# A hybrid decoder step: the samples' rows move into the ninth RWKV tile, and the rope key's projection runs two token pieces side by side

### What does this kernel compute?

```python
z = x @ lp['w_in']
u_a, g_a, u_b, g_b, c_q, c_kv, k_r, g_c = jnp.split(z, SPLIT_IDX, axis=-1)
...
def step(s, inp):                       # _rwkv7_branch, one token; s is a 64x64 state per head
    r_t, w_t, k_t, v_t, kk_t, a_t = inp
    sa = jnp.einsum('bhij,bhj->bhi', s, -kk_t)
    s = s * w_t[:, :, None, :] + sa[..., None] * (kk_t * a_t)[:, :, None, :] + v_t[..., None] * k_t[:, :, None, :]
    return s, jnp.einsum('bhij,bhj->bhi', s, r_t)
...
s_fin, o = lax.scan(step, s_prev.astype(F32), xs)   # the prompt from a zero state, each sample from its own
```

### What was edited?

The samples' 64 rows become the last 64 rows of tile 8 (rows 64 to 127, beside the prompt's 16), so there are 9 tiles and not 11. Four samples now share a chunk of 32 rows, and constants for this tile alone (`tail`) mask them from each other. Tile 8 has two state steps, its prompt chunk and then all samples: the reads multiply a zero-masked copy of the factors (`flat_m`) with each sample's state, and the writes give the states of four samples side by side in 256 columns, from masked values (`um`, `vm`). In the projection the rope key's 64 columns are computed for four pieces of 276 tokens, two at a time in the two halves of the output's partitions.

```diff
+KR_G = T // 4
-RT = RT_P + NB * CH // P
+RT = RT_P
-RS0 = RT_P * P
+RS0 = RROWS - NS
+SEQ_CH = CH // TS
...
+            def rope_key(i):
...
+                for pair in range(2):
+                    for k in range(DK):
+                        for half in range(2):
+                            n = 2 * pair + half
+                            last = nc.tensor.matmul(zb[i % 2][pair][64 * half:64 * half + 64, 0:KR_G],
+                                                    z_weights(m, g)[:, k, lo:lo + Z_W[i]],
+                                                    xT[:, k, n * KR_G:(n + 1) * KR_G], start=k == 0, stop=k == DK - 1)
...
+                    for n in range(4 if name == "kr" else 0):
+                        last = nc.scalar.copy(kr[64:P, n * KR_G:(n + 1) * KR_G],
+                                              bank[n // 2][64 * (n % 2):64 * (n % 2) + 64, 0:KR_G])
...
-            return [range(C4)]
-        return [range(c, c + 1) for c in range(C4) if chunk(t, c) < NP_CH]
+        return [range(c, c + 1) for c in range(C4)] if t < LAST_T else [range(1), range(2, C4)]
...
+            def clear(t, _):
+                if t == LAST_T:
+                    pool.wait_ge(s_rkv, 3 * RT)
+                    nc.gpsimd.memset(flat_m, 0.0).then_inc(s_pl, 1)
...
+            def split_values(t, _):
+                if t == LAST_T:
...
+                    nc.gpsimd.tensor_tensor(vm[SMP], of_each(v_sb[SMP, t % 3, :]), own_rows, ALU.mult).then_inc(s_pl, 1)
...
+                if of_samples(t, k):
+                    pe.wait_ge(s_wte, t + 2)
+                    pe.wait_ge(s_u, steps_to(t) + k)
+                    for i in range(SEQ_CH):
+                        for hf in range(2):
+                            for kind in range(2):
+                                for c in range(2):
+                                    for p in range(2):
+                                        r = slice(64 * p, 64 * p + 64)
+                                        n = kind * P + hf * HD
+                                        last = nc.tensor.matmul(bank[p][rows(2 + c), n:n + HD],
+                                                                masked(kind, hf, i)[r, c * CH:(c + 1) * CH],
+                                                                s_in[r, SEQ_CH * c + i, hf, :],
+                                                                start=i == 0 and hf == 0 and kind == 0, stop=kind == 0,
+                                                                skip_group_check=True)
...
+                if of_samples(t, k):
+                    pe.wait_ge(s_pl, 2)
+                    pe.wait_ge(s_wu, RT)
+                    for c in range(2):
+                        if c == 1:
+
+                            pe.wait_ge(s_wr, NP_CH + 1)
+                        for hf in range(2):
+                            for p in range(2):
+                                out = bank[4 + hf][64 * p:64 * p + 64, c * 2 * P:(c + 1) * 2 * P]
+                                nc.tensor.matmul(out, bk[rows(2 + c), t % 3, 0, head(hf, p)],
+                                                 um[rows(2 + c), :, head(hf, p)], start=True, stop=False)
+                                last = nc.tensor.matmul(out, bk[rows(2 + c), t % 3, 1, head(hf, p)],
+                                                        vm[rows(2 + c), :, head(hf, p)], start=False, stop=True)
+                        last.then_inc(s_wr, 1)
...
+                if t == LAST_T:
+                    act.wait_ge(s_pl, 1)
+                    for hf in range(2):
+                        for kind in range(2):
+                            src = bank[6][:, hf * P:(hf + 1) * P] if kind == 0 else fm[:, t % 2, hf, P:2 * P]
+                            last = nc.scalar.copy(masked_all(kind, hf),
+                                                  src[:, SMP].rearrange("p (c i x) -> p i c x", c=2, i=SEQ_CH))
+                    last.then_inc(s_wte, 1)
...
+                if of_samples(t, k):
+                    link(last)
+                    last = nc.vector.tensor_tensor(um[SMP], of_each(flat(u)[SMP]), own_rows, ALU.mult)
```

More of the change, by code:

```diff
@@ L82 @@
 C_N = C_M8 + TP % P
+L_MI, L_MS, L_GT, L_MX = range(4)
+L_ME = 4 * P
+L_ROW = L_ME + CH
+L_TOT = L_ROW + SEQ_CH
+L_N = L_TOT + 1 + NB
 KEYS = 8
 def constants():
-    c = np.zeros((P, C_N), np.float32)
+    c = np.zeros((P, C_N + L_N), np.float32)
     i = np.arange(P)[:, None]
@@ L109, in constants @@
     row = np.arange(RROWS)
-    held = (row < TP) | ((row >= RS0) & ((row - RS0) % CH < TS))
+    held = (row < TP) | (row >= RS0)
     c[:, C_ROW:C_ROW + RT] = held.reshape(RT, P).T
@@ L115, in constants @@
     c[:, C_M8:C_N] = np.where(j <= i % (TP % P), 0.0, NEG)
+    tail = c[:, C_N:]
+    j = np.arange(P)[None, :]
+    own = np.where(i < P - NS, i // CH, P + i // TS)
+    same = own == np.where(j < P - NS, j // CH, P + j // TS)
+    for n, m in enumerate((i <= j, i < j, i > j)):
+        tail[:, n * P:(n + 1) * P] = m & same
+    in_ch = (i < P - NS) | (s // TS == d // TS)
+    tail[:, L_MX * P:L_ME] = np.concatenate([(s < d) & (s // 16 == d // 16) & in_ch, (s <= d) & in_ch,
+                                             (s < d) & in_ch, (s <= d) & in_ch], axis=1)
+    tail[:, L_ME:L_ROW] = (s // 16 < d // 16) & (i < P - NS)
+    tail[:, L_ROW:L_TOT] = s // TS == np.arange(SEQ_CH)[None, :]
+    tail[:, L_TOT:L_TOT + 1] = i < CH
+    tail[:, L_TOT + 1:] = (i - (P - NS)) // TS == np.arange(NB)[None, :]
     c[:, C_EPS] = 1e-6
@@ L158 @@
 PW_AT = 26422
+TAIL_AT = PW_AT + 2 * H_C * NOPE + 2 * H_C * P + 2 * H_C * VD
 WUKT_AT = 23095
@@ L206, in decoder @@
         m.mixed = sb("mixed", [P, DK, T])
-        m.ub = sb("ub", [P, 2, 1 + RROWS])
+        m.ub = sb("ub", [P, 2, 1 + RROWS + P])
         m.cq = sb("cq", [P, 2, T])
@@ L275, in project_block @@
     ua_s = [ua[:, b, CX + TP:].rearrange("p (s t) -> p s t", s=NB) for b in range(2)]
-    ub_s = [ub[:, b, 1 + RS0:].rearrange("p (s t) -> p s t", s=NB) for b in range(2)]
-    ub_h = [ub[:, b, RS0:RS0 + NB * CH].rearrange("p (s t) -> p s t", s=NB) for b in range(2)]
+    ub_s = [ub[:, b, 1 + RS0:1 + RROWS].rearrange("p (s t) -> p s t", s=NB) for b in range(2)]
+    ub_h = [ub[:, b, 1 + RS0 + P:1 + RROWS + P].rearrange("p (s t) -> p s t", s=NB) for b in range(2)]
     zb = [m.bank[0:3], m.bank[3:6]]
@@ L315, in _ @@
             if layer == 0:
-                sp.dma_start(const[:, :], m.consts).then_inc(m.s_const, 16)
+                sp.dma_start(const[:, :], m.consts[:, 0:C_N]).then_inc(m.s_const, 16)
                 sp.dma_start(m.pages_in[:, :], m.pages_at).then_inc(m.s_const, 16)
@@ L337, in _ @@
             sp.dma_start(rw.w2[LORA:LORA + 1], m.prow[layer, LORA:LORA + 1, 0:2, :]).then_inc(m.s_ld, 16)
-            sp.wait_ge(s_shift, 1)
+            sp.wait_ge(s_shift, 2)
             sp.dma_start(m.o_shift[layer], shend).then_inc(s_out, 16)
@@ L357, in _ @@
             pool.wait_ge(s_par, N_PAR)
+            pool.wait_ge(s_ze, Z_TILES.index("ub1") + 1)
+            nc.gpsimd.tensor_copy(ub[:, :, 1 + RROWS:], ub[:, :, RROWS - P:RROWS]).then_inc(s_shift, 1)
+            pool.wait_ge(s_shift, 1)
             for b in range(2):
                 nc.gpsimd.tensor_copy(ub_h[b][:, :, 0:1], shift[:, b, :].rearrange("p (s o) -> p s o", o=1))
-            pool.wait_ge(s_ze, Z_TILES.index("ub1") + 1)
-            for b in range(2):
                 nc.gpsimd.tensor_copy(shend[:, b, 0:1], ub[:, b, TP:TP + 1])
@@ L371, in product @@
                 lo = Z_AT[i] - Z_AT[Z_LOADS[g]]
-                rows = slice(64, P) if Z_TILES[i] == "kr" else slice(0, P)
-                return nc.tensor.matmul(zb[i % 2][n][rows, 0:G], z_weights(m, g)[:, k, lo:lo + Z_W[i]],
+                return nc.tensor.matmul(zb[i % 2][n][:, 0:G], z_weights(m, g)[:, k, lo:lo + Z_W[i]],
                                         xT[:, k, span(n)], start=k == 0, stop=k == DK - 1)
+            def rope_key(i):
+                g = max(j for j in range(N_ZL) if Z_LOADS[j] <= i)
+                lo = Z_AT[i] - Z_AT[Z_LOADS[g]]
+                for pair in range(2):
[5 more added lines that the diff above has]
+                                                    xT[:, k, n * KR_G:(n + 1) * KR_G], start=k == 0, stop=k == DK - 1)
+                return last
             for job, i in Z_JOBS:
@@ L393, in _ @@
                         pe.wait_ge(s_ze, i - 1)
-                    for n in range(NG):
+                    if Z_TILES[i] == "kr":
+                        last = rope_key(i)
+                    for n in range(NG if Z_TILES[i] != "kr" else 0):
                         for k in range(DK):
@@ L430, in _ @@
                     b = int(name[-1]) if name != "kr" else 0
-                    for n in range(NG):
+                    for n in range(4 if name == "kr" else 0):
+                        last = nc.scalar.copy(kr[64:P, n * KR_G:(n + 1) * KR_G],
+                                              bank[n // 2][64 * (n % 2):64 * (n % 2) + 64, 0:KR_G])
```

(118 more changed lines are left out.)

### What does the profiler show before the change?

One profiled execution on the slowest core, in us unless ns is written; L12 is line 12 of the kernel. 1 busy time (PEld: TensorE's weight loads), 2 busy tenths in 40 slices (PEclk: granted clock), 3 DMA queues, 4 the chain that ended last, 5 costly groups with the idle time before them and its releaser, 6 DMA issues. The chain is left out here.

```text
span 2219.4 us, 55745 instructions
## 1 busy us (share of the span) xinstructions
PE 2049.8 (92%) x24578; PEld 1330.7 (60%) x24578; DVE 1076.1 (48%) x2577; ACT 682.0 (31%) x1853; POOL 226.4 (10%) x225
## 2 busy tenths in 40 slices
PE   8999978997999999999989999789979999999997
PEld 4665667775566566754456656577754665667543
DVE  2016047674566457833320160477745664588333
ACT  1122044443455442310012220444434554423100
POOL 0000000001000024301100000000010000243022
PEclk9999989997999989999999999899979999899999
DMA  5102010000000337732111020100000003377221
GB/s 199 48 1 85 0 40 4 4 4 22 2 1 1 86 149 277 266 124 71 63 59 48 1 85 1 40 4 4 4 23 1 1 1 86 152 282 258 87 78 57
DMA packets 49843, 150.85 MB, mean 68 GB/s; under 512 B 15106, under 2 KB 19458, under 8 KB 40132
## 3 DMA queue, kind: packets, MB, share of 16 engines
q1 hardware_dynamic: 37316, 71.79, 9.7%
q0 software_dynamic: 12288, 75.51, 9.2%
HBM read 129.70 MB, written 12.86 MB: 64 GB/s over the span
## 5 line engine op out<-in xcount | busy, mean ns | idle before, releaser
L373 PE MATMUL psum<-work 128*128 128x368 f32 (+1 forms) x1632 | 515.3, 477 | 8.9 <-DMA work<-w_z 6.6
L373 PEld LDWEIGHTS psum<-work 128*128 128x128 f32 (+1 forms) x1632 | 308.1, 189 | 212.7 <-issue 26.7
L2191 PE MATMUL psum<-work,mixed 128*128 128x512 f32 (+1 forms) x576 | 252.9, 600 | 1.6 <-PEq L1863 1.6
L2191 PEld LDWEIGHTS psum<-work,mixed 128*128 128x128 f32 (+1 forms) x576 | 107.8, 188 | 140.3 <-issue 140.3
L2059 DVE STREAM_TRANSPOSE work<-work 128x1024 f32<-128x1024 f32 x128 | 150.5, 1214 | 0.4 <-issue 0.3
L1635 ACT ACTIVATE work<-psum,work 128x128 f32<-128x128 f32 (+8 forms) x130 | 97.9, 753 | 160.5 <-DVE work L1738 160.0
L1519 PE MATMUL psum<-work 96*128 96x512 f32 (+3 forms) x384 | 139.6, 498 | 3.7 <-ACT work L1635 2.1
L1803 POOL DMA_INDIRECT work<-cache_ckv,pages x64 | 60.7, 948 | 623.4 <-PE psum L1469 386.4
L1963 PE MATMUL psum<-work,ckv 128*64 128x256 f32 x1024 | 118.0, 382 | 0.7 <-ACT ckv L2018 0.7
L1519 PEld LDWEIGHTS psum<-work 96*128 96x128 f32 x384 | 68.4, 193 | 62.4 <-issue 45.8
L2239 DVE SCALAR_TENSOR_TENSOR work<-work,psum 128x512 f32<-128x512 f32 (+1 forms) x36 | 23.1, 683 | 166.2 <-PE psum L2191 166.2
(11 more groups left out here) (260 smaller groups left out, 3130.5 us busy)
## 6 DMA issues: line engine op xcount, KB each, us to landing
work<-w_z SPq DMA_DIRECT2D x4, 2560.0 KB, 11.3
work<-w_out SPq DMA_DIRECT2D x4, 2048.0 KB, 9.0
xres<-work SPq DMA_DIRECT2D x16, 512.0 KB, 2.9
work<-xT SPq DMA_DIRECT2D x4, 1104.0 KB, 8.9
work<-x_tok SPq DMA_DIRECT2D x8, 512.0 KB, 3.9
work<-xres SPq DMA_DIRECT2D x8, 512.0 KB, 4.2
work<-w_z SPq DMA_DIRECT2D x1, 2304.0 KB, 12.7
o_ckv<-ckv SPq DMA_DIRECT2D x2, 1104.0 KB, 4.3
```

The source lines that it names most:

```text
L373: return nc.tensor.matmul(zb[i % 2][n][rows, 0:G], z_weights(m, g)[:, k, lo:lo + Z_W[i]], xT[:, k, span(n)], start=k == 0, stop=k == DK - 1)
L2191: last = nc.tensor.matmul(yb[t % 2][half][0:n, :], m.mixed[:, k, lo:lo + n], wo[half][:, k, :], start=k == 0, stop=k == DK - 1)
```

### What were the times without the change?

| | |
|---|---|
| median of 3 runs | 2222.6 us (2220.37 to 2223.26) |
| the profiled execution | 2221.23 us, its span 2219.4 us, mean granted clock 0.964 |
| TensorE (PE) busy | 2049.8 us, 92% of the span |
| VectorE (DVE) busy | 1076.1 us, 48% |
| ScalarE (ACT) busy | 682.0 us, 31% |
| GpSimd (POOL) busy | 226.4 us, 10% |
| all DMA | 150.85 MB, 68 GB/s |

### What was predicted before the run?

Both places were taken as bound by TensorE or a chain through it. Per layer, the RWKV end falls from 75.6 to 39 us (36.6 less) and the projection by 7: 2 x (36.6 + 7) = 87 us, so 2135 us, 2120 to 2152.

### Faster or slower?

The edit saved 3.5% of the run time.

The change takes 2145.3 us (median of 4 runs, 2140.4 to 2155.3) against 2222.9 us (4 runs, 2220.4 to 2230.0): a ratio of 0.9651, 95% interval 0.961 to 0.9693. The profiled execution has a span of 2141.6 us, 77.8 us less than before's.

What follows compares the result with a forecast made beforehand.

Steps and rivals of the forecast that it cites:

- each tile is one iteration of 16 to 22 us: RWKV block: each tile is one pipeline iteration, so removing two tiles helps take 36.6 us off each layer.
- The second term: Projection: the rope key's matmuls overlap in two 64-column halves, costing 8.0 us instead of 15.1, 7 us less per layer.
- The step that failed in its size: RWKV block's end after the change: tile 8's iteration 17.5 us plus drain 21.5 us, 39 us in each layer.
- The old end: RWKV block before the change: from the solve of tile 8 to the end, 75.6 us in a layer.
- the samples' step lies on the chain: RWKV drain grows by the samples' 64 masked reads, 3 us, and VectorE's masking with 16 writes, 3.5 to 7 us.
- The way to a slower kernel that the prediction named: Tile 8: samples' reads and writes without overlap, 52 us against some 8; halves not overlapping either, about 2237 us; slower 0.02.

### Why was the prediction right, and where it was off?

The kernel was forecast to take 2135 us, 2120 to 2152, and took 2145.3.

The main cause of the gain is that each layer's RWKV pipeline has two iterations fewer, since the samples no longer have tiles of their own. With this part alone the kernel took 2160.2 us against 2225.1 on the same chip, 65 us of the gain. The prediction said that each tile is one iteration of 16 to 22 us and that what goes with a tile comes off the end. That held: with the two tiles gone and the samples' state step left out as well, the block's end, from VectorE's first product for tile 8 to the attention's first matmul, fell from 74.1 to 34.9 us in layer 0.

The second term was the rope key, 7 us in each layer because two 64-column matmuls would run in the two halves of the array at once, as the sample attention's already do. It held: the tile went from 15.0 to 7.6 us, and with the rope key's change alone the kernel took 2208.2 us against 2225.1. With the same 32 matmuls issued half after half the tile took 12.4 us and the kernel 2152.7 us. The Trainium skill, "TensorEngine Tiling (Array Packing)", section Tiling Modes, says that different tiles of the array can run their weight loads and matmuls in parallel. The trace agrees: with the halves alternating, records start in pairs 6 or 7 ns apart.

The step that failed in its size is the end of the block after the change, put at 17.5 us for tile 8's iteration and 21.5 us for the drain, which is all that follows from tile 8's first state read on. Measured were 17.9 and 23.6 us in layer 0, 19.5 and 27.6 us in layer 1. That is 0.4 + 2.1 + 2.0 + 6.1 = 10.6 us over, as much as lies between 2135 and 2145. That it comes out so evenly is luck, as smaller differences nearly cancel. The old end was taken as 75.6 us in both layers, from 1.6 us ahead of tile 8's first product in layer 0; from that product it took 74.1 and 75.2 us, which makes 1.9 us less to gain. The attentions and the output took 1.5 us more. Against this, the RWKV blocks up to that product took 3.2 us less, and the stretches with a projection gave 15.4 us and not 14.

The reason for most of the excess is TensorE's clock. The granted clock over this end was 0.68 in layer 0 and 0.57 in layer 1, where 1.0 is 2.4 GHz and 0.5 is 1.2 GHz. In slices of 4 us, TensorE alone, the changed kernel shows in layer 1, during tile 8's solve:
```profile
1533.00:1537.00 4.00, 3.49 (x150) 1.00 0.02 4
1537.00:1541.00 4.00, 3.00 (x190) 1.00 0.02 4
1541.00:1545.00 4.00, 2.45 (x102) 0.87 0.01 4
1545.00:1549.00 4.00, 3.68 (x98) 0.50 0.02 4
```
The preparation of a next tile, large matmuls that stood between the solve's small ones, is gone from this iteration, TensorE's busy time drops to 3.0 and 2.45 us of 4, and the clock falls to its lower level and stays there to the end of the block. In layer 0 it falls in the solve as well, is back at 1.00 from 483 to 491 us, and falls again during the samples' writes. Which part of the activity lets it fall isn't shown: other slices with some 3.0 us busy kept the full clock.

The kernel before had the same fall in its last iteration (a clock of 0.69 there), but after the change the fall also meets the samples' step: its 64 masked reads took 2.0 us at full clock (layer 0) and 3.64 us at half (layer 1). The prediction took the time for tile 8's iteration from that old last iteration, 16.4 us at a clock of 0.69, without asking what the added work would cost at half clock.

With one or two extra matmuls, whose results nobody uses, ahead of each solve stage and a few in the drain, the clock stood at 0.91 to 0.96 there and the kernel took 2128.9 and 2132.9 us. With one, layer 1's iteration and drain took 17.0 and 21.5 us, about the sizes forecast, so there the clock is shown as the cause. In layer 0 the iteration fell to 16.7 us and the drain stayed at 24.0 us, as the clock fell once more during the writes; with two, that drain took 21.5 us but the iteration 19.5 us, by the extra matmuls' own time. The Trainium skill, "TensorE: Matmul & The Clock Gate", Part 1, puts it so: "the default state is throttled, and activity releases the throttle"; the extra matmuls agree.

That the samples' step lies on the chain was foreseen, with 3 us for the reads, the masking and 3.5 to 7 us for the writes. Measured were 2.0 and 3.64 us for the reads and 6.0 and 7.5 us for the writes; with the step left out, the block's end was 6.6 us shorter in layer 0 and 11.2 us in layer 1. The route was not foreseen: VectorE computes the samples' new states before it finishes tile 7's output, and TensorE transposes that ahead of tile 8's output product, so the whole step delays the last product (it began at 499.8 us, after the transpose at 499.2 us, in layer 0).

The way to a slower kernel that the prediction named, reads and writes of the samples one after the other without overlap, did not occur: the 128 read records took 2.0 us together at full clock. Its price was also misread: 0.31 us is the time of four overlapping read records in the row that it cites, and a single one takes 0.21 to 0.24 us in that trace.

The times of the single runs go with the mean granted clock: the changed kernel's four runs go from 2140.4 us at 0.961 to 2155.3 us at 0.955, and twelve runs of the kernel before from 2219.0 us at 0.965 to 2238.4 us at 0.957. That the clock sets this scatter is likely but not shown.

### What carries over to other kernels?

Rows that pad a tile of their own cost a whole iteration of a latency-bound pipeline: look for a tile with room, and price what the shared tile adds at the place where it lands, here on the chain of the drain. A 64-column matmul leaves half of the array free, and two of them overlap if neighbours in program order use different halves (15.0 to 7.6 us for the tile here). When work is taken from beside a chain of small matmuls, look at the granted clock of that stretch: what is left may run at half speed.

### What was unexpected in the hardware?

With the rope key's halves issued one after the other, four pairs of matmul records at each change of half still started 5 to 57 ns apart, where within a half the records start 232 or 233 ns apart. So some matmuls of the next half seem to have begun before the last ones of the half before, though the trace doesn't name a record's half: 12.4 us and not 14.9 for the tile. And 22 extra matmuls in the end of the RWKV block, 44 records beside 759, made that stretch shorter: 38.4 us against 47.1 in layer 1, and 40.7 against 41.5 in layer 0.
